# A gather whose stationary operand takes every fourth column, with its source kept in the natural order

## The diff under test

The two parts are written in the order of `xh`, and the gather reads every fourth column of a half as its stationary operand. The helpers `by_fours` and `by_chunks` go.

```diff
-        def by_fours(a):
-            return a.rearrange("p (h q c) -> p h c q", h=2, c=4)
-
-        def by_chunks(a):
-            return a.rearrange("p (h c q) -> p h c q", h=2, c=4)
+        def every_fourth(x_part, t, cc):
+            o = 4 * P * (cc // 4)
+            return x_part[:, t, o + cc % 4:o + 4 * P:4]
...
-                            ins = pe.matmul(b[:, c * w:(c + 1) * w], x_part[:, t, cc * P:(cc + 1) * P],
+                            ins = pe.matmul(b[:, c * w:(c + 1) * w], every_fourth(x_part, t, cc),
                                             slots[:, t, 0:w], start=(t == 0 and x_part is x_hi),
                                             stop=(t == T - 1 and x_part is x_lo))
...
-                act.activation(by_chunks(x_hi[:, t, :]), by_fours(xh[:, t, :]), ACT.Copy).then_inc(hi_ready, 1)
+                act.activation(x_hi[:, t, :], xh[:, t, :], ACT.Copy).then_inc(hi_ready, 1)
...
-                        dve.tensor_tensor(by_chunks(x_lo[:, t, :]), by_fours(xh[:, t, :]),
-                          by_chunks(x_hi[:, t, :].bitcast(F32)), ALU.subtract)\
-                           .then_inc(lo_ready, 1)
+                        dve.tensor_tensor(x_lo[:, t, :], xh[:, t, :], x_hi[:, t, :].bitcast(F32), ALU.subtract).then_inc(lo_ready, 1)
```

## The computation

```python
h = rms_norm(x, norm2_g[l]) * (1.0 + sc2) + sh2
x = x + g2 * grouped_moe(h, router_w, router_b, moe_w_gu[l], moe_w_down[l])

def grouped_moe(h, router_w, router_b, w_gu, w_down):
    ...                                   # every token t picks two experts with gates
    gu = jnp.einsum('td,edf->etf', t, w_gu)
    g, u = split_cols(gu, (EXPERT_FF, EXPERT_FF))
    act = jax.nn.silu(g) * u * gate_dense.T[:, :, None].astype(t.dtype)
    y = jnp.einsum('etf,efd->td', act, w_down)
```

## Where the time went without the edit

| | |
|---|---|
| median of 3 runs | 883.48 us (882.83 to 889.16) |
| the profiled execution | 887.03 us, span 885.2 us |
| mean granted TensorE clock | 0.973 |
| TensorE products | busy 809.4 us, 91% |
| TensorE weight loads | busy 412.9 us, 47% |
| VectorE / ScalarE | busy 329.3 us, 37% / 168.2 us, 19% |
| bytes moved | 294.05 MB, mean 332 GB/s |
| gather, loads of `x_hi` and `x_lo` | 128 each, mean 190 ns and 191 ns |
| chain that ended last | PE 53%, issue 24%, DMA 13%, DVE 4%, ACT 4% |

### One profiled run, no edit

The page is one execution under the profiler, slowest core; times in us unless marked ns, Lnnn a source line. Parts: engine busy times, 40 slices in busy tenths (PEclk is TensorE's granted clock), DMA queues, the critical chain, the costliest instruction groups (busy, mean ns, idle before and its releaser), DMA issues.

```text
span 885.2 us, 12081 instructions
## 1 busy us (share of the span) xinstructions
PE 809.4 (91%) x5006; PEld 412.9 (47%) x5006; DVE 329.3 (37%) x821; ACT 168.2 (19%) x403; POOL 14.5 (2%) x61
## 2 busy tenths in 40 slices
PE   4899999999999999977999999898999999999864
PEld 2466454454333332322868778764454333333221
DVE  1177542373121101102689765435572121111102
ACT  2032231331011000002201323442511111100001
POOL 2000001000000000000000000000000000000000
PEclk9988999989999999989999999999999999999978
DMA  9999999597799999999999425202977799999993
GB/s 347 389 340 390 354 338 352 224 406 277 297 379 423 425 428 423 428 423 401 386 386 386 164 96 190 97 1 71 430 313 287 303 430 424 425 424 426 429 422 152
DMA packets 65115, 294.05 MB, mean 332 GB/s; under 512 B 2721, under 2 KB 3361, under 8 KB 49185
## 3 DMA queue, kind: packets, MB, share of 16 engines
q1 hardware_dynamic: 64352, 290.62, 82.9%
q10 hardware_dynamic: 560, 2.10, 0.6%
q0 software_dynamic: 144, 0.52, 0.1%
HBM read 292.18 MB, written 1.05 MB: 331 GB/s over the span
## 4 chain that ended last, share of the span: by engine, by line
PE 53%; issue 24%; DMA 13%; DVE 4%; ACT 4%; SPq 3%; POOL 0%; DVEq 0%; POOLq 0%
PE bank L840 14%; PE bank L836 11%; PE bank L1080 9%; DMA ring<-w_gu_dram 6%; PE bank L1102 4%; DMA ring<-w_down_dram 3%; DMA ring<-ada_w_dram 3%; PE bank L1066 3%; SPq L511 2%; PE bank L725 2%; PE bank L1117 2%; PE bank L749 2%; PE bank L685 2%; PE bank L907 1%; ACT tail L1285 1%
## 5 line engine op out<-in xcount | busy, mean ns | idle before, releaser
L1080 PE MATMUL bank<-ring,scr 128*64 128x512 f32 (+1 forms) x1024 | 194.0, 620 | 26.9 <-DMA ring<-w_gu_dram 14.6
L840 PE MATMUL bank<-hT,ring 128*128 128x256 f32 x640 | 142.0, 381 | 0.4 <-DVE hT L1641 0.4
L840 PEld LDWEIGHTS bank<-hT,ring 128*128 128x128 f32 x640 | 120.5, 190 | 17.9 <-issue 1.2
L1080 PEld LDWEIGHTS bank<-ring,scr 128*64 128x64 f32 (+1 forms) x1024 | 55.9, 130 | 152.0 <-issue 129.3
L1102 PE MATMUL bank<-ring,scr 128*64 128x512 f32 (+1 forms) x544 | 102.4, 597 | 1.4 <-DMA ring<-w_down_dram 1.0
L2069 DVE TENSOR_TENSOR hT<-bank,gb 128x512 f32<-128x512 f32 x28 | 19.4, 692 | 190.2 <-PE bank L1102 190.2
L836 PE MATMUL bank<-ring,hT 128*128 128x512 f32 x128 | 61.1, 635 | 0.6 <-DMA ring<-ev_w_in_dram 0.6
L1477 ACT ACTIVATE scr<-bank 128x256 f32<-128x256 f32 (+1 forms) x42 | 19.1, 455 | 206.3 <-PE bank L1091 119.9
L836 PE MATMUL bank<-ring,xh 128*128 128x512 f32 x128 | 57.0, 598 | 0.7 <-ACT xh L1285 0.7
L1117 PE MATMUL bank<-hT,scr 64*128 64x512 f32 x224 | 55.6, 615 | 1.8 <-DVE hT L2069 1.8
L1102 PEld LDWEIGHTS bank<-ring,scr 128*64 128x64 f32 (+1 forms) x544 | 29.3, 127 | 59.8 <-issue 57.6
(11 more groups left out here) (252 smaller groups left out, 668.8 us busy)
## 6 DMA issues: line engine op xcount, KB each, us to landing
ring<-w_gu_dram SPq DMA_DIRECT2D x60, 2048.0 KB, 19.8
ring<-w_down_dram SPq DMA_DIRECT2D x28, 2048.0 KB, 17.5
ring<-ada_w_dram SPq DMA_DIRECT2D x24, 2048.0 KB, 15.7
ring<-od_w_in_dram SPq DMA_DIRECT2D x9, 2048.0 KB, 20.0
ring<-ev_w_in_dram SPq DMA_DIRECT2D x5, 2048.0 KB, 19.5
ring<-w_down_dram SPq DMA_DIRECT2D x8, 1024.0 KB, 27.3
scr<-w_gu_dram SPq DMA_DIRECT2D x10, 512.0 KB, 6.3
ring<-ev_w_out_dram SPq DMA_DIRECT2D x2, 2048.0 KB, 16.8
```

The lines of the kernel that those rows point to most:

```text
L840: ins = pe.matmul(banks[h][:, m * 256:(m + 1) * 256], w[:, c, (2 * h + m) * P:(2 * h + m + 1) * P], x_part[:, c, :], start=(c == 0 and m = ...
L1080: ins = pe.matmul(b[o:o + r, :].rearrange("p (u f) -> p u f", u=2), h[:, c, r * i:r * i + r], wm, start=(first and c == 0), stop=(last and ...
```

## Timing with the edit

The edit cost 2.4% of the run time.

The changed kernel takes 907.62 us (median of 4 runs, 903.23 to 911.89) against 884.37 us before (median of 4): the ratio is 1.0236, with a 95% interval of 1.0193 to 1.0279. The profiled execution took 911.89 us, with a span of 910.1 us and a mean granted clock of 0.969. Lines have moved up by two to four: the gather is L1064 instead of L1066, gate-up L1078 instead of L1080, the high part L1304 instead of L1306.

The account below looks back on a forecast made before the run. Around the gather TensorE was taken to bound the kernel, with the weight stream saturated from about 260 us. 180 x 0.09 = 16 us, less 3 us saved, gave 13 us net: 896 us, range 879 to 912 us.

Parts of the forecast that it names:

- A longer load shows at once: Gather products: following each other every 117 ns at 128 and 256 slots alike, the load is already as long or longer.
- The size of the slower load: Gather's 256 stationary loads, columns 16 bytes apart: 60 to 130 ns more each, likeliest 90 ns; contiguous pace about one in four.
- What lies where the weights set the pace is absorbed: From about 260 us TensorE's losses are mostly absorbed; some 180 of 256 products, 90 per layer, count: 16 us.
- The writes: High-part writes in natural order: 2.1 us each becomes about 1.3 us, saving up to 1.6 us per layer, 3 us in all.

## Review

### Why the prediction was right, and where its terms were off

**The outcome.** The prediction gave 896 us, 879 to 912 us, and slower by over 1% as the likeliest; measured were 907.62 us against 884.37 us, ratio 1.0236. The main cause: with its columns 16 bytes apart, a 128x128 stationary operand takes 329 ns to load instead of 190 ns, and the gather's 256 products follow each other every 233 to 241 ns instead of 117 to 119 ns. With every contiguous product of the gather done twice, which holds TensorE for just as long, the kernel before took 905.53 us instead of 883.72 us; with the loads made contiguous again and the new writes kept, the changed kernel took 879.04 us.

**A longer load shows at once (right).** The prediction argued that products of 128 and of 256 slots follow each other at nearly the same pace, so that the load is as long as the product. So it is: nothing of the slower load is hidden. The added time of the gathers is 192 x 0.114 us + 64 x 0.123 us = 29.8 us; from start to start the traces give 30.1 us.

**The size of the slower load (off).** The prediction took 60 to 130 ns more for each product, likeliest 90 ns; it is 114 to 123 ns, inside the range and above the likeliest value. The weak step is the reading of a row: the transposition of every second column (load 207 ns) was set against a contiguous transposition (141 ns), and the 66 ns were carried over to the gather. But the gather's own contiguous load takes 190 ns, so the transposition's fast load is not its base; and with the gather's columns 8 bytes apart, at 256 slots, the spacing stayed at 119 ns. That the range held was luck. What the steps show is a cost by distance in bytes: none at 8, 57 ns at 12, 114 ns at 16, and nearly level beyond. The Trainium skill, "SBUF — State Buffer", section "Door 1: The DMA port swizzle", tells of lines of 16 bytes and of full bandwidth with two hits or more in a line. By that rule steps of 1 and 2 elements are fast and 4 and beyond slow, and the spacings agree; where the same note counts 4 fp32 as free, the 233 ns at step 4 decide against it. As an estimate from the line of that page and these spacings: 128 columns touch 64 lines at a step of 2, 96 at 3 and 128 from 4 on, and 119, 176 and 233 ns are 1.8 to 1.9 ns for each line. The count of lines alone does not explain the small differences beyond step 4, 228 ns at steps of 5 and 6 and 241 ns at 8.

**What lies where the weights set the pace is absorbed (right).** The prediction counted 180 of the 256 products, those up to about 260 us and their like in layer 1, where it called TensorE busy without a gap (the profile before has 19.80 of 20.00 us busy from 200 to 220 us). It put TensorE's waits for weights from 260 us on; in fact TensorE was busy throughout from 260 to 300 us, and its gaps begin after 300 us. Strided loads in the first two groups of experts alone cost 19.3 us (903.06 against 883.72 us), in the last two groups alone 7.6 us (891.28 us), at 128 products each. Less the clock's 3.9 us, the early ones cost 15.4 us, all of 128 x 0.117 us. The late ones added 15.1 us to the gather in the trace, and TensorE's idle time fell by 7.2 us; the 7.6 us of the late ones are 65 products' worth, where the prediction had 52. Together they are 193 products' worth instead of 180.

**The granted clock (missing).** The sum had no term for it. In each layer the clock falls to half during the first strided gather, and the 32 gate-up products behind it take 9.30 us and 8.61 us instead of 7.02 us: 3.9 us. With contiguous products twice the clock stayed at 1.00 there and the gate-up products took 7.02 us. Over the whole expert stages, though, the gate-up products took only 1.2 us more than before (207.1 against 205.9 us), as the other gate-up products took 2.7 us less. A part of that is clock again: at the end of layer 1 the mean was 0.87 from 840 to 880 us before and 0.94 from 840 to 900 us after. So 3.9 us is what the fall costs where it happens; how much of the whole difference is due to the clock is open.

**The writes (right in size, not visible in the changed kernel's profile).** The prediction took 3 us saved. With the new writes alone TensorE waited 2.5 us less in the norms, and the kernel was 4.7 us faster by the medians (2.5 to 8.7 us), a part of which goes with the granted clock (0.981 in the mean of the runs instead of 0.976). The high part went from 2.10 us to 1.06 us, where the prediction had scaled 1.3 us from a copy of 512 elements. In the profile of the changed kernel the stretches in front of the gathers were no shorter than before (25.91 and 24.95 us against 25.52 and 24.19 us), at a lower granted clock (0.80 and 0.86 against 0.87 and 0.93).

**The sum with measured terms.** By the medians, 19.3 us for the early loads, clock included, and 7.6 us for the late ones, less 4.7 us for the writes, make 22.2 us; measured were 23.2 us. In the traces the gathers added 30.1 us to the expert stages and the gate-up products 1.2 us, and TensorE's idle time fell by 4.9 us, 4.5 us of it waits for weights (15.6 us before, 11.1 us after): together the 26.3 us by which the stages grew.

### What to carry to other kernels

A permutation has to be paid somewhere: in the write it cost 0.8 to 1.0 us for each of eight elementwise instructions, in the stationary operand 0.12 us for each of 256 loads. Before moving a stride into a stationary operand, compare the spacing of its products with their width: where the load is already as long as the product, an added nanosecond lengthens the spacing; for 4-byte elements a step of 2 was free here, at 256 slots, while a step of 4 doubled the spacing. To size the cost, take rows of the same kind of load, and count only the products that lie where TensorE and not the weight stream sets the pace.

### What the runs showed of the hardware

The pace of the strided load does not follow TensorE's granted clock. In the changed kernel's first gather the clock falls to half at about 194 us; the products then last 0.43 us instead of 0.40 us, and still start 0.23 to 0.24 us apart (start us, us):

```profile
193.35 0.40 PE L1064 MATMUL bank<-slots,x_hi 128*128 128x128 f32 x1
193.58 0.40 PE L1064 MATMUL bank<-slots,x_lo 128*128 128x128 f32 x1
...
195.46 0.43 PE L1064 MATMUL bank<-slots,x_lo 128*128 128x128 f32 x1
195.70 0.43 PE L1064 MATMUL bank<-slots,x_hi 128*128 128x128 f32 x1
195.93 0.43 PE L1064 MATMUL bank<-slots,x_lo 128*128 128x128 f32 x1
```

A TensorE that shows busy throughout can still lose its clock: it showed no idle time in the first strided gather, yet the granted clock went from its upper level (2.4 GHz) to the lower (1.2 GHz) while it waited for loads; from 186 to 206 us it was 0.83 in the mean. Layer 1 did the same, and so did both layers of the two other kernels whose first gathers read every fourth column. In the kernel before and in the three others whose first gathers were contiguous, the one with contiguous products twice among them, the clock stayed at its upper level there in both layers. Why it falls is not shown beyond that.

While the load was contiguous, products of 128 slots followed each other every 111 to 112 ns. The Trainium skill, "TensorE: Matmul & The Clock Gate", section "LDWEIGHTS (loading the stationary operand)", lets the time of a load go with its number of columns, an estimate of 107 ns for 128, and the trace agrees within 5%. With the same 128 columns 16 bytes apart, the runs here show 233 ns.
